# A transformer layer on one core: the last output tile and the first MLP pair by token halves, and one plain step fewer

**Profiler page.** How to read it: one execution, slowest core, us unless ns; L and a number is a source line. 1 busy time by engine, 2 the same in 40 slices (tenths; PEclk the granted TensorE clock), 3 DMA queues, 4 the chain that set the end, 5 groups by cost and what they waited for, 6 DMA issues and landing times.

```text
span 2184.9 us, 33020 instructions
## 1 busy us (share of the span) xinstructions
PE 2156.6 (99%) x11054; PEld 1825.6 (84%) x11054; DVE 1735.8 (79%) x2442; ACT 897.3 (41%) x1259; POOL 262.6 (12%) x313
## 2 busy tenths in 40 slices
PE   8999999999999999999999999999999999999997
PEld 6888888877777887888888888888888888888887
DVE  7897776788877988798889888898888755999434
ACT  4434333455562114344444444444444433434222
POOL 6012222100022330000000000000000100000222
PEclk9999999999999999999999999999999999999999
DMA  9995666544427872233333333333333743434333
GB/s 351 348 374 158 213 214 221 180 170 170 148 103 289 294 280 85 96 126 115 120 118 126 123 117 118 120 127 122 116 120 119 253 150 125 135 103 163 114 97 111
DMA packets 140614, 362.25 MB, mean 166 GB/s; under 512 B 22072, under 2 KB 54984, under 8 KB 140048
## 3 DMA queue, kind: packets, MB, share of 16 engines
q1 hardware_dynamic: 129184, 322.22, 43.7%
q0 software_dynamic: 10224, 38.61, 4.9%
q10 hardware_dynamic: 1152, 0.73, 0.1%
HBM read 341.80 MB, written 19.71 MB: 165 GB/s over the span
## 4 chain that ended last, share of the span: by engine, by line
PE 97%; DVE 2%; DMA 0%; ACT 0%; issue 0%; SPq 0%; DVEq 0%; ACTq 0%
PE PS L1097 18%; PE P L1097 12%; PE S L1097 6%; PE T L1097 6%; PE P L790 4%; PE PS L790 4%; PE PS L791 4%; PE PS L792 4%; PE P L792 4%; PE P L791 4%; PE T L790 3%; PE T L792 3%; PE T L791 3%; PE T L1144 2%; PE T L1143 2%; PE T L1145 2%
## 5 line engine op out<-in xcount | busy, mean ns | idle before, releaser
L1793 DVE TENSOR_TENSOR W_lo<-raw,W_hi 128x1024 fp32r<-128x1024 f32 (+1 forms) x189 | 229.8, 1216 | 165.4 <-ACT W_hi L1247 163.9
L1247 ACT ACTIVATE W_hi<-raw 128x1024 fp32r<-128x1024 f32 (+1 forms) x189 | 193.5, 1024 | 390.6 <-PE T L792 113.6
L2313 DVE TENSOR_TENSOR W_lo<-raw,W_hi 128x1024 fp32r<-128x1024 f32 x191 | 233.4, 1222 | 54.8 <-ACT W_hi L1577 50.6
L1577 ACT ACTIVATE W_hi<-raw 128x1024 fp32r<-128x1024 f32 x191 | 202.1, 1060 | 178.2 <-PE P L1097 90.9
L2316 DVE TENSOR_TENSOR raw<-raw 128x1024 f32<-128x1024 f32 x192 | 233.6, 1217 | 0.1
L1577 ACT ACTIVATE H<-raw 128x1024 fp32r<-128x1024 f32 x145 | 153.1, 1056 | 167.5 <-DVE raw L2316 93.8
L1097 PE MATMUL P<-H,W_hi 128*128 128x512 f32 x760 | 190.3, 392 | 0.1
L2313 DVE TENSOR_TENSOR H<-raw,H 128x1024 fp32r<-128x1024 f32 x145 | 176.5, 1218 | 0.0
L790 PE MATMUL PS<-H,W_hi 128*128 128x512 f32 x432 | 174.2, 403 | 0.9 <-DVE W_lo L1793 0.8
L790 PE MATMUL P<-H,W_hi 128*128 128x512 f32 x416 | 168.0, 404 | 4.3 <-DVE H L2046 2.6
L792 PE MATMUL PS<-H,W_lo 128*128 128x512 f32 x432 | 169.2, 392 | 0.0
(11 more groups left out here) (419 smaller groups left out, 4528.3 us busy)
## 6 DMA issues: line engine op xcount, KB each, us to landing
raw<-in_w_gu SPq DMA_DIRECT2D x176, 512.0 KB, 3.3
raw<-in_w_in SPq DMA_DIRECT2D x72, 512.0 KB, 4.2
adar<-in_w_ada SPq DMA_DIRECT2D x72, 512.0 KB, 4.2
att<-in_w_ada SPq DMA_DIRECT2D x32, 1024.0 KB, 10.7
att<-in_w_ada SPq DMA_DIRECT2D x56, 512.0 KB, 4.8
raw<-in_w_out SPq DMA_DIRECT2D x32, 512.0 KB, 5.2
raw<-in_w_down SPq DMA_DIRECT2D x32, 512.0 KB, 3.5
raw<-in_w_down SPq DMA_DIRECT2D x32, 448.0 KB, 3.3
```

The source lines that it names most:

```text
L1247: act.activation(w_parts(slot)[0][:, 0:cols], raw[:, raw_slot * PW:raw_slot * PW + cols], ACT.Copy).then_inc(hi_done, 1)
L1577: act.activation(form_parts(slots[a])[0], raw_form(FORM_RAW[a]), ACT.Copy).then_inc(hi_done, 1)
L1793: dve.tensor_tensor(lo[:, 0:cols], raw[:, raw_slot * PW:raw_slot * PW + cols], hi[:, 0:cols].bitcast(F32), ALU.subtract).then_inc(lo_done, 1)
L2313: dve.tensor_tensor(lo, raw_form(FORM_RAW[a]), hi.bitcast(F32), ALU.subtract).then_inc(lo_done, 1)
```

**Old kernel.**

- time, median of three runs: 2186.78 us (2185.64 to 2186.95)
- the profiled execution's own time / its span: 2186.41 / 2184.9 us
- PE busy: 2156.6 us (99%)
- PE weight loads busy: 1825.6 us (84%)
- VectorE busy: 1735.8 us (79%)
- ScalarE busy: 897.3 us (41%)
- GpSimd busy: 262.6 us (12%)
- mean granted PE clock: 0.998 of full speed
- chain that ended last: PE 97%, VectorE 2%

**Computes.**

```python
def reference(x, c, w_ada, b_ada, norm1_g, w_in, ..., w_out, norm2_g, w_gate, w_up, w_down, final_g):
    mod = silu(c) @ w_ada + b_ada
    sh1, sc1, g1, sh2, sc2, g2 = jnp.split(mod, 6, axis=-1)
    h = rms_norm(x, norm1_g) * (1 + sc1) + sh1
    mix = attention_groups(h @ w_in)          # neighbourhood and differential attention, 16 heads
    x = x + g1 * (mix @ w_out)
    h2 = rms_norm(x, norm2_g) * (1 + sc2) + sh2
    ff = (silu(h2 @ w_gate) * (h2 @ w_up)) @ w_down
    x = x + g2 * ff
    return rms_norm(x, final_g)
```

**Modification.**

- The last output tile is multiplied for tokens 0 to 255 and then for 256 to 511, into two banks; update, square, sum and root follow by half.
- The first pair takes its first eight channel tiles by token half too (192 products of 256 columns with the last output tile's), then the other eight whole. Its four weight pieces have places of their own (`ENTRY`), two in the space of the forms. The ten products into an unused bank are gone.
- h2 is made two tiles at a time. VectorE multiplies by the root; ScalarE applies scale and shift, once into the high part and once as the full value, which goes to where the forms are made; VectorE subtracts.
- The forms are made in place from these full values, in two parts of 1024 columns, under the second and third plain step. `NPL` falls from 4 to 3.
- ScalarE squares the new tiles of x, VectorE adds them; GpSimd did both.
- 9 rows of the modulation weights are taken for each pair of output tiles (8 before) and 2 for the last.
- In the seven-product steps two more products (A22, S3) begin with the low weights.

```diff
-NPL = 4
+NPL = 3
...
-AO = 8
+AO = 9
...
+        W3 = [T2[0][:, n * PW:n * PW + PW] for n in range(2)]
+        W4 = [T3[0][:, n * PW:n * PW + PW] for n in range(2)]
+        late_step = (overlay + 12 * TW - sq_at) // 4
+        h2_late = nc.alloc_sbuf_tensor_at("h2_late", [P, late_step + TW], F32, offset=sq_at)
+        T2 = (*T2[0:2], h2_late[:, late_step:late_step + TW])
+        T4 = (*T4[0:2], h2_late[:, 0:TW])
...
+        def norm_tiles(j):
+            return (2 * (j % 4), j // 4) if j < HALF else (HALF + 2 * (j - HALF), None)
+        def norm_part(ap, j):
+            k, th = norm_tiles(j)
+            tiles = ap[:, k * S:(k + 2) * S].rearrange("p (t n) -> p t n", n=S)
+            return tiles if th is None else tiles[:, :, th * HS:th * HS + HS]
+        def norm_stage(j):
+            n = S if j < HALF else 2 * S
+            c0 = (j % 4) * S if j < HALF else (j % 2) * 2 * S
+            return att[:, c0:c0 + n].rearrange("p (t n) -> p t n", t=2)
+        def h2_full(j):
+            k, th = norm_tiles(j)
+            if th is not None:
+                return (T1, T3)[th][2][:, k * HS:(k + 2) * HS].rearrange("p (t n) -> p t n", n=HS)
+            a = h2_late[:, (k - HALF) * HS:(k - HALF) * HS + HS]
+            return bass.AP(a.tensor, a.offset, [a.ap[0], [HS, 2], [late_step, 2], a.ap[1]])
...
+        ENTRY = {"first": (2, 0), "second": (4, 1), "third": (3, 2), "fourth": (1, 3)}
...
-            token_sum(1)
-            pe.wait_ge(lo_done, MLP0 + 1)
-            for i in range(10):
-                pe.matmul(Pb[1][:, :], W_hi[:, 0:P], W_hi[:, 0:S], start=True, stop=True)
-            pair(MLP0, Pb, lambda k: pe.wait_ge(mlp_ready, k + 1))
+                    out_tile(2 * i + b, b)
+            out_tile(KT - 2, 0)
...
+            def half_tile(bank, slot, k, th, start, stop):
+                wh, wl = [w[:, (k % HALF) * P:(k % HALF) * P + P] for w in w_parts(slot)]
+                xh, xl = [half_cols(x[:, k * S:k * S + S], th) for x in (H_hi, H_lo)]
+                out = half_cols(bank, th)
+                pe.matmul(out, wh, xh, start=start, stop=False, skip_group_check=True)
+                pe.matmul(out, wh, xl, start=False, stop=False, skip_group_check=True)
+                return pe.matmul(out, wl, xh, start=False, stop=stop, skip_group_check=True)
...
+            def sum_half(th):
+                pe.wait_ge(last_added, KT - 2 + th + 1)
+                pe.matmul(half_cols((Mb, Ob)[th], th), ones[:, :], half_cols(sqacc, th), start=True, stop=True)\
+                    .then_inc(stat_made, 1)
+            pe.wait_ge(x_new, KT - 2)
+            for th in range(2):
+                for h in range(2):
+                    if th == 0:
+                        pe.wait_ge(lo_done, (MLP0 - 1, MLP0 + 2)[h])
+                    for k in half_kts(h):
+                        if (th, h, k) == (1, 0, SUM_AT):
+                            sum_half(0)
+                        mm = half_tile(LAST_BANKS[th], h, k, th, k == 0, k == KT - 1)
+                    if th == 1:
+                        mm.then_inc(used, 1)
+                if th == 0:
+                    mm.then_inc(half_done, 1)
+            for th in range(2):
+                for k in range(HALF):
+                    if k % 2 == 0:
+                        pe.wait_ge(mlp_ready, th * HALF // 2 + k // 2 + 1)
+                    if (th, k) == (0, SUM_AT):
+                        sum_half(1)
+                    for b, what in enumerate(("first", "second")):
+                        if (th, k) == (0, 0):
+                            pe.wait_ge(lo_done, MLP0 + b)
+                        mm = half_tile(Pb[b], ENTRY[what][0], k, th, th == 0 and k == 0, False)
+                        if (th, k) == (1, HALF - 1):
+                            mm.then_inc(used, 1)
+            seen = set()
+            for b, k in PAIR2:
+                if b not in seen:
+                    pe.wait_ge(lo_done, MLP0 + b + 3)
+                    seen.add(b)
+                if b == 0 and k % 2 == 0:
+                    pe.wait_ge(mlp_ready, HALF + (k - HALF) // 2 + 1)
+                mm = whole_tile(Pb[b], ENTRY[("third", "fourth")[b]][0], k, k == KT - 1)
...
-                form(f, "A22", Pb[1], T4c)
+                form(f, "A22", Pb[1], T4c, reopen=True, low_first=not first)
...
-                form(f, "S3", Sb[1], T3c)
+                form(f, "S3", Sb[1], T3c, reopen=True, low_first=not first)
...
+            def out_square(m, slot):
+                act.wait_ge(x_new, m + 1)
+                act.activation(sq[:, slot * S:slot * S + S], X[:, bass.ds(m * S, S)], ACT.Square).then_inc(last_sq, 1)
+            def half_square(th):
+                act.wait_ge(half_new, 1) if th == 0 else act.wait_ge(x_new, KT)
+                act.activation(half_cols(sq[:, S:2 * S], th), half_cols(X[:, (KT - 1) * S:], th), ACT.Square).then_inc(last_sq, 1)
+            def half_root(th):
+                act.wait_ge(stat_made, th + 2)
+                act.activation(half_cols(root, th), half_cols((Mb, Ob)[th], th), ACT.Ln, bias=eps[:, 0:1], scale=1.0 / D)\
+                    .then_inc(log_made, 1)
+                act.wait_ge(log_made, th + 3)
+                act.activation(half_cols(rstd, th), half_cols(root, th), ACT.Exp, scale=-0.5).then_inc(root_made, 1)
...
+            def h2_parts(j):
+                act.wait_ge(t_made, j + 1)
+                k, _ = norm_tiles(j)
+                src, hi, full = norm_stage(j), norm_part(H_hi, j), h2_full(j)
+                for dst in (hi, full):
+                    for t in range(2):
+                        x, y = src[:, t], dst[:, t]
+                        if j >= HALF and dst is full:
+                            x = x.rearrange("p (h n) -> p h n", h=2)
+                        mm = act.activation(y, x, ACT.Identity, bias=mod[:, 3 * KT + k + t:3 * KT + k + t + 1],
+                                            scale=s2[:, k + t:k + t + 1])
+                mm.then_inc(h2_hi, 1)
+            act.wait_ge(last_added, KT - 3)
+            half_square(0)
+            half_root(0)
+            h2_parts(0)
+            h2_parts(1)
+            half_square(1)
+            h2_parts(2)
+            half_root(1)
+            for j in range(3, 6):
+                h2_parts(j)
...
+            for j in range(6, 12):
+                h2_parts(j)
...
+            def add_square(m, slot):
+                dve.wait_ge(last_sq, m + 1)
+                if not isinstance(m, int) or m > 1:
+                    dve.wait_ge(last_added, m - 1)
+                dve.tensor_tensor(sqacc[:, :], sqacc[:, :], sq[:, slot * S:slot * S + S], ALU.add).then_inc(last_added, 1)
...
+            def last_half(th):
+                dve.wait_ge(half_done, 1) if th == 0 else dve.wait_ge(used, MLP0)
+                xh = half_cols(X[:, (KT - 1) * S:], th)
+                dve.scalar_tensor_tensor(xh, half_cols(LAST_BANKS[th], th), mod[:, 3 * KT - 1:3 * KT], xh, ALU.mult, ALU.add)\
+                    .then_inc(x_new if th else half_new, 1)
...
+            def scaled(j):
+                if j < HALF:
+                    dve.wait_ge(root_made, norm_tiles(j)[1] + 3)
+                free = {4: 1, 5: 2, 6: 3, 7: 4, 8: 6, 9: 8, 10: 9, 11: 10}.get(j)
+                if free:
+                    dve.wait_ge(h2_hi, free)
+                by = rstd[:, :] if j >= HALF else half_cols(rstd, j // 4)
+                n = S if j >= HALF else HS
+                dve.tensor_tensor(norm_stage(j), norm_part(X, j), by.unsqueeze(1).broadcast_to([P, 2, n]), ALU.mult)\
+                    .then_inc(t_made, 1)
+            def h2_low(j):
+                dve.wait_ge(h2_hi, j + 1)
+                lo, hi, full = norm_part(H_lo, j), norm_part(H_hi, j).bitcast(F32), h2_full(j)
+                if j >= HALF:
+                    lo, hi = [x.rearrange("p t (h n) -> p t h n", h=2) for x in (lo, hi)]
+                dve.tensor_tensor(lo, full, hi, ALU.subtract).then_inc(mlp_ready, 1)
...
+            last_half(0)
+            add_half_square(0)
+            for j in range(3):
+                scaled(j)
+            h2_low(0)
+            last_half(1)
+            h2_low(1)
+            add_half_square(1)
+            scaled(3)
+            h2_low(2)
+            for j in range(4, 12):
+                scaled(j)
+                h2_low(j - 1)
+                if j == 7:
+                    split(MLP0 + 3, *ENTRY["fourth"])
+            h2_low(11)
...
+            def make_t(v):
+                s0, cols = 4 * v, slice(v * PW, v * PW + PW)
+                b11, b12, b22, b21 = [t[2][:, cols] for t in (T1, T3, T2, T4)]
+                dve.tensor_tensor(b11, b11, b12, ALU.subtract).then_inc(t_step, 1)
                 dve.wait_ge(t_step, s0 + 1)
-                dve.tensor_tensor(T1[2][:, half], b11, b12, ALU.subtract).then_inc(t_step, 1)
+                dve.tensor_tensor(b12, b22, b12, ALU.subtract).then_inc(t_step, 1)
                 dve.wait_ge(t_step, s0 + 2)
```

(172 more changed lines are left out.)

125 lines of the change are left out of this document (44 added, 81 removed).

**Forecast.** The prediction took TensorE to set the time, busy for 2156.6 of 2184.9 us. From 2186.8 us it took 1.6 for the join and 2.2 for the saved plain step: 2183.0 us, 8 in 10 between 2178.0 and 2187.5.

**Effect.** The edit hardly moved the run time (+0.14%).

| | before | changed |
|---|---|---|
| time, median of 20 runs each | 2186.14 us (2185.06 to 2187.37) | 2189.17 us (2187.78 to 2191.25) |
| ratio to before, 95% interval | | 1.0014 (1.0008 to 1.0021) |
| profiled execution's time / span | 2186.41 / 2184.9 us | 2188.86 / 2187.0 us |
| PE busy / ScalarE busy | 2156.6 / 897.3 us | 2152.5 / 920.6 us |

What follows compares the result with a forecast made beforehand.

Steps and rivals of the forecast that it cites:

- the price of four activations of 256 columns: At the join, ScalarE's four h2 activations would take 1.55 us, against 1.43 for PE's group of twelve products.
- PE's waits in the first pair: At the join, PE would wait for ScalarE 6 us in all, about 3 of them at the second half's root.
- a gain of 1.6: Join between output projection and MLP: 9.5 us removed, less 1.9 added and 6 of waits, about 1.6 us gained.
- What I took out: At the join, 8.0 us before the first MLP product and about 1.5 us in the first pair, 9.5 removed.
- The wait for the second half's root: In the first pair, PE would wait about 3 us where that root stands between parts 2 and 3.
- My way to the other side: At the join, PE's clock falls in the waits, costing 6 us more: 2189 us; slower by over 0.2% given 0.06.
- what left GpSimd: The squares moved away from GpSimd were said to have been off the path; no size was given.
- A gain that I had set to nothing: Low-first products would change an order in which PE does not wait: nothing gained.
- The saved plain step: In the MLP, a step in form products takes 19.53 us, a plain one 21.75: 2.2 us gained, all on the path.
- Products of 256 columns: At the join, they start 0.12 us apart; 96 whole products becoming 192 halves would cost 1.3 us.

**Why the prediction was wrong.**

I had forecast 2183.0 us (2178.0 to 2187.5), and 2189.17 was measured.

- **The main cause: ScalarE, which now makes h2 twice, cannot feed PE at the join.** From the update of the last whole output tile to the first silu the changed kernel takes 47.5 us, the kernel before 43.3. With the second, full-value activations of h2 left out this stretch takes 39.1 us and the kernel 2181.1 us, 8.1 less than the changed one and 5 less than before. So it is those 24 activations that turn the gain into a loss: had they been free, the token halves would have won about 4 us there. (In this run the low part and the forms have other values; all products stay.)
- **The term of the sum that failed was the price of four activations of 256 columns.** I took 1.55 us from activations that only copy. Those of h2 take scale and bias from per-channel vectors: 0.587 us each and not 0.418, one every 0.49 us, 1.97 us for four; of 512 columns 0.802 us, one every 0.71. PE uses a half-wide part of twelve products in 1.43 us and a whole one in 2.72, ScalarE needs 1.97 and 2.83. Over eight half-wide parts the missed 0.42 us is 3.4 us, and for the whole parts I had set no price of their own. PE's waits in the first pair were 8.5 us, against 6 forecast, and the join lost 4.2 us where I forecast a gain of 1.6. Of these 5.8 us the waits are 2.5; 3.3 more are products at the lower clock behind two of the waits, which the sum had not counted; with the clock held up most of that time becomes waiting for ScalarE. The smaller terms nearly cancel. The Trainium skill, "ScalarE: Activation LUTs", section "What ACT_TABLE_LOAD costs", states 186 ns + 0.833 ns a column, about 93 ns more for each pointer operand, and about 93 ns of overlap between neighbours; for 256 columns and two such operands that is 585 ns, an estimate from that page which the trace's 587 ns bears out.
- **What I took out was there to take.** I had counted 8.0 us between the output projection and the MLP and 1.5 us by which the first pair outlasts its 96 products. The first is down to 0.9 us between two starts. The second was read too small: before the change the pair's products started from 837.82 to 861.57 us, 2.2 us more than 96 times 0.227. And two token sums stayed in the stream, not one, 0.9 us in all where I had put 0.6.

```profile
861.57 0.39 PE L792 MATMUL PS<-H,W_lo 128*128 128x512 f32 x1
```

- **The wait for the second half's root**, which I had put at about 3 us, was there: 3.0 us, PE's longest at the join. With half of ScalarE's work gone 2.0 us of it stayed, probably since the sum of the second half sits in PE's stream behind parts that wait for ScalarE; that was not tried.
- **My way to the other side named the right time and the wrong cause.** I had put 2189 us on PE's clock falling in the waits. It did fall, to 0.52 and 0.55 of full speed (1.2 GHz) behind waits of 3.0 and 2.0 us. With idle products in both waits it stayed at 2.4 GHz, the join was 0.7 us shorter, and the kernel took 2189.3 us: no gain in the median, because ScalarE's last part lands when it lands. That the number 2189 came out is luck. The Trainium skill, "TensorE: Matmul & The Clock Gate", "Part 1: The HAM clock gate (the "warmup" mystery)", describes the clock as held at half rate until activity releases it; by that rule the idle products keep the clock, and the trace agrees (granted clock 1.00 from 838.0 to 845.2 us and from 852.9 to 858.9).
- **A loss that I did not see: about 2 us at the start of the output projection.** I had called what left GpSimd off the path, and did not follow what came to VectorE for it: additions, and a ninth row of the modulation weights. In the first pair of output tiles three rows and an addition stand ahead of the second weight split, the first row lands late, and PE waits 2.5 us for the low part. With the three rows moved behind that split the kernel took 2187.1 us, 2.1 less. The wait was 1.4 to 2.5 us in five profiled executions, of the changed kernel and of four variants that leave this stretch alone, and in three of them the granted clock fell as well behind it (0.91 of full speed over 680 to 700 us).
- **A gain that I had set to nothing: 1.6 us** by the traces. PE does not wait in the seven-product steps, but beginning two more of a step's block products with the low weights makes a step 19.49 us in place of 19.53. With the old order put back 40 steps took 1.6 us longer, and the kernel 1.0 us by its median.
- **The saved plain step was right**: forecast 2.2 us; with four plain steps put back the kernel took 2191.2 us, 2.1 more, and the stretch with the step in it 2.3 more.
- Products of 256 columns cost what was said: they start 0.12 us apart.

With the measured terms the sum closes: -0.9 by chance ahead of the change, +2.7 over the output projection, +4.2 at the join, -2.3 with the saved plain step and -1.6 over the seven-product steps give 2.1 us, the difference of the two spans. The medians of 20 runs, which the chance part touches less, differ by 3.0.

Not settled by these runs: how much of the 2.0 us behind the second root would go if its sum stood elsewhere in PE's stream was not tried, and neither was the change with the full values made by another engine.

**What to carry to other kernels.**

When work is cut into halves to start a consumer sooner, price the producer's instruction in the very form that it will have (columns, scale and bias from memory or not) and compare its rate with the consumer's: here 1.97 against 1.43 us decided. A stage that is fed too slowly is not helped by keeping its clock up. When an operation leaves an idle engine, look at the first few microseconds of the engine that gets it: the order there, not the total load, made PE wait.

**What was not expected of the hardware.**

- Two GpSimd memsets of 128x2048 (1.81 us each) held up a VectorE copy of 128x2 for 3.62 us, which takes 0.17 us otherwise:

```profile
815.25 3.62 DVE L2372 COPY modp<-st 128x2 f32<-128x2 f32 x1
```

- The same wait of 2.0 us does not always lower PE's clock. Behind it the granted clock was 0.54 to 0.55 in three executions and 1.00 in a fourth, the one with the three modulation rows moved.

- Eight products of 512 columns take 1.84 us behind eight of 256 and 1.81 behind others of 512; saving two such changes a step is worth 0.04 us.
